# The two weighing products of an attention quad put next to each other, in front of the next unit's second turned part

### What does this kernel compute?

```python
z = einsum('bhqd,bhkd->bhqk', q_blk, k) * scale
log_beta = log_sigmoid(z)
log_keep = where(visible, log_beta - z, 0.0)
log_w = log_beta + cumsum(log_keep, axis=3, reverse=True) - log_keep
w = where(visible, exp(log_w), 0.0)
return einsum('bhqk,bhkd->bhqd', w, v)      # what the weighing products compute
```

### What was edited?

In `slot(U)` the single weighing product of the unit before, done in the slots with U mod 4 = 3 and 0, is taken out. In its place the slots with U mod 4 = 0 do both weighing products of the quad before, one behind the other, ahead of the second turned part. After the loop the last quad's two stand together, as before, with one call more.

```diff
@@ slot(U)
                 turn(U, 0)
                 if U + 3 < PAIRS * NU:
                     scores(U + 3)
+                if U and U % 4 == 0:
+                    weigh(U - 2)
+                    weigh(U - 1)
                 if parts > 1:
                     turn(U, 1)
-                if U and (U - 1) % 4 > 1:
-                    weigh(U - 1)
                 if parts > 2:
                     turn(U, 2)
@@ after the loop over the slots
+            weigh(PAIRS * NU - 2)
             weigh(PAIRS * NU - 1)
```

### What does the profiler show before the change?

How to read it: one execution, slowest core, us unless ns; L and a number is a source line. 1 busy time by engine, 2 the same in 40 slices (tenths; PEclk the granted TensorE clock), 3 DMA queues, 4 the chain that set the end, 5 groups by cost and what they waited for, 6 DMA issues and landing times. The chain is left out here.

```text
span 2826.3 us, 48664 instructions
## 1 busy us (share of the span) xinstructions
PE 2739.4 (97%) x19450; PEld 2504.9 (89%) x19450; DVE 1991.0 (70%) x2494; ACT 1073.0 (38%) x1938; POOL 1237.3 (44%) x1058
## 2 busy tenths in 40 slices
PE   8999998999999999999999999899999999999998
PEld 7999997888989999999998998788887888887886
DVE  6766535887468777777778444477747888888777
ACT  5222324554444323333434101467644333334333
POOL 3000024556155656565563000233324666665765
PEclk9999998999999999999999999999999999999999
DMA  4333332232302232234431335455420233335432
GB/s 130 91 90 84 91 126 87 93 100 73 96 7 87 98 113 88 97 128 156 158 125 56 140 102 173 137 117 118 94 60 17 99 106 100 104 109 186 164 130 90
DMA packets 215995, 298.40 MB, mean 106 GB/s; under 512 B 9915, under 2 KB 151372, under 8 KB 215772
## 3 DMA queue, kind: packets, MB, share of 16 engines
q1 hardware_dynamic: 205194, 257.01, 29.0%
q0 software_dynamic: 10368, 38.21, 4.0%
q10 hardware_dynamic: 210, 0.07, 0.0%
HBM read 212.08 MB, written 83.19 MB: 104 GB/s over the span
## 5 line engine op out<-in xcount | busy, mean ns | idle before, releaser
L2085 DVE TENSOR_TENSOR RL<-RAW,RH 128x512 fp32r<-128x512 f32 (+1 forms) x408 | 414.7, 1018 | 203.4 <-ACT RH L1496 202.2
L1496 ACT ACTIVATE RH<-RAW 128x512 fp32r<-128x512 f32 (+1 forms) x408 | 248.3, 616 | 666.2 <-POOL RAW L1123 241.2
L2777 PE MATMUL PS<-QP,RH 128*128 128x512 f32 x1584 | 489.6, 390 | 0.0
L2780 PE MATMUL PS<-QP,RH 128*128 128x260 f32 x1584 | 416.5, 284 | 0.0
L2779 PE MATMUL PS<-QP,RH 128*128 128x260 f32 x1584 | 416.5, 284 | 0.0
L2777 PEld LDWEIGHTS PS<-QP,RH 128*128 128x128 f32 x1584 | 298.6, 189 | 62.0
L2777 PE MATMUL PS<-QP,RL 128*128 128x512 f32 x792 | 310.1, 392 | 9.2 <-DVE RL L2085 6.0
L2779 PEld LDWEIGHTS PS<-QP,RH 128*128 128x128 f32 x1584 | 301.8, 191 | 0.0
L2780 PEld LDWEIGHTS PS<-QP,RH 128*128 128x128 f32 x1584 | 301.3, 190 | 0.0
L1123 POOL TENSOR_TENSOR RAW<-RAW 128x512 f32<-128x512 f32 (+1 forms) x136 | 208.5, 1534 | 153.4 <-DVE RL L2085 148.1
L2342 PE MATMUL PS<-YH,WL 128*128 128x348 f32 (+1 forms) x744 | 241.0, 324 | 3.1 <-DVE WL L1717 3.1
(11 more groups left out here) (375 smaller groups left out, 7016.9 us busy)
## 6 DMA issues: line engine op xcount, KB each, us to landing
RAW<-in_ffn_w_gate_up SPq DMA_DIRECT2D x44, 1024.0 KB, 5.2
s_in<-obuf POOLq DMA_DIRECT2D x32, 520.0 KB, 4.4
raw<-in_gdn_w_in SPq DMA_DIRECT2D x32, 512.0 KB, 4.1
RAW<-in_ffn_w_down SPq DMA_DIRECT2D x16, 1024.0 KB, 5.3
QF<-s_a SPq DMA_DIRECT2D x12, 1040.0 KB, 8.5
QF<-s_a SPq DMA_DIRECT2D x12, 1024.0 KB, 7.3
s_a<-ua SPq DMA_DIRECT2D x22, 520.0 KB, 2.8
s_a<-ua SPq DMA_DIRECT2D x22, 512.0 KB, 3.3
```

The source lines that it names most:

```text
L1496: act.activation(m.RH[n % m.ring][:, 0:kn, :], m.weight_block(p, i), ACT.Copy).then_inc(m.f_hi[0], 1)
L2085: dve.tensor_tensor(m.RL[n % m.ring][:, 0:kn, :], m.weight_block(p, i), m.RH[n % m.ring][:, 0:kn, :].bitcast(F32), ALU.subtract).then_inc( ...
L2777: done = pe.matmul(acc, w, x, start=first, stop=last)
L2780: done = pe.matmul(acc[:, 1, :], w, x[:, 1, :], start=first, stop=last)
```

### How fast was the old version?

| | us |
|---|---|
| median of three runs (lowest, highest) | 2825.72 (2825.02, 2827.98) |
| the profiled execution | 2828.04 |
| its span from first to last instruction | 2826.3 |
| granted TensorE clock, mean of the span | 0.988 |
| attention loop, from the first scores to the last weighing product | about 1782 to 2072 |
| 1900 to 1950: PE / PEld / DVE / ACT / POOL busy | 47.24 / 40.99 / 36.78 / 34.26 / 17.78 |
| 1950 to 2000: the same | 48.01 / 41.98 / 36.70 / 35.61 / 14.79 |
| granted clock in both stretches | 1.00 |
| scan of 1040, 912, 784, 656 elements, mean | 2.32, 2.06, 1.79, 1.52 |
| the two additions of biases for one half, mean | 0.55 and 0.28 |

### Did it help?

The edit cost 0.6% of the run time.

The changed kernel is slower: median 2844.9 us (2839.0 to 2845.1) against 2826.6 (2825.0 to 2828.0) for the kernel before on the same chip, a ratio of 1.006 with a 95% interval of 1.0042 to 1.0077. In a second comparison, with five runs of it and 21 of the kernel before, it took 2841.5 (2839.2 to 2843.8) against 2826.4 (2821.6 to 2830.2), 1.0054 (1.0041 to 1.0066). So it costs 15 to 18 us by these medians, where 11.9 was predicted.

What follows compares the result with a forecast made beforehand. The loop was taken as close to TensorE's own work, with short waits. Terms 5.0 (D) + 6.5 (A to C) - 0.25 (first pair) + 0.7 (last) gave 11.9 us, so 2837.6 us; forecast range 2833 to 2842, chance 0.60.

Steps and rivals of the forecast that it cites:

- A: Crossing from block 7 to block 6 (u4): stand for the scan, then ScalarE's late copies; +0.65 us a pair.
- B: Crossing from block 6 to 5 (u8): the scan ends late and TensorE stands 0.71 us; 0.52 more a pair.
- D: Crossing into the next pair (u0): 0.55 us stand for the scan, then u1 waits for a copy; 0.71 a pair.
- C: Crossing from block 5 to 4 (u12): scan ends early enough, no stand; -0.09 us a pair.
- VectorE on top: Forecast range 2842 to 2848 us for VectorE's delay added to the forecast; chance 0.08.
- First pair: Loop's first pair: an existing 0.77 us scan wait at u6 takes up A, B and C only save; -0.25.
- Price (b): ScalarE's copy of the next quad's first turn must wait for the long weighing product, holding its in-order queue; no separate size.
- Price (a): The next quad's first turn waits for its VectorE scan, formerly covered by the long weighing product; no separate size.
- Price (c): Without the short weighing product between them, turns follow at once and need copies not yet made; no separate size.
- Part of the stands: Rival: scan stands and ScalarE's delay overlap, each pair paying about 0.9 us; 2832 us, range 2829 to 2833, chance 0.17.
- Faster: Rival: form changes are saved and stands fall into existing waits; 6.2 us less, 2819.5, range 2817 to 2822, chance 0.09.
- Slower still, by VectorE: Rival: at pair start, bias addition delays u2's scan, adding 0.3 to 0.8 us in 7 pairs; 2840 to 2844.

Runs made afterwards that it cites:

- e3: The changed kernel with a third buffer for long units, so the first part's copy no longer waits for the long weighing product: 2839.4 us, ratio 1.0048.
- e5: The kernel before, with each long unit's scan run over half of its elements only: 2825.5 us, ratio 0.9998.
- e6: The changed kernel, with each long unit's scan run over half of its elements only: 2826.5 us, ratio 1.0000.
- e2: The kernel before with only the short weighing product moved ahead of the second turned part, the long one left in place: 2833.4 us, ratio 1.0025.
- e4: Against the kernel before, both weighing products together but ahead of the next quad's first turn: 2831.0 us, ratio 1.0021.
- e8: The changed kernel with ScalarE's copy of the last pair's result done after u3 instead of after u4: 2838.8 us, ratio 1.0046.

### Why was the prediction right, and where it was short?

**Direction and mechanism held.** The forecast was slower, by a stand for the scan at A, B and D and none at C, with a change of form saved. The trace shows the stands at these three places and not at C, the first copy held by the long product, u1's wait for a copy, and VectorE's wait at 1.64 where 1.6 was said. The period was to be 35.3 and is 35.73. The median of 2844.9 lies 2.9 above the 2833 to 2842 given to the forecast, in the stretch given to "VectorE on top", and 0.9 above the 2844 that closes the wider stretch. The second comparison's 2841.5 lies inside both. The forecast of 2837.6 is 4 to 7 us short.

**The sum, term by term (predicted, measured; us).** The prediction walked from turn to turn, so its terms have to be read there: from u1's first turn to u7's (A), to u9's (B), to u13's (C) and to the next u1's (D). D 0.71, 0.85. A 0.65, 0.81. B 0.52, 0.61. C -0.09, -0.07. (The table above splits the same 2.19 at the sigmoids, which puts part of D's growth at C.) First pair -0.25, +0.10 (at the sigmoids). Last pair 0.7, 0.8. The loop was to grow by 11.9 and grew by 14.9, by the table's split 7 x 0.83 + 6 x 1.37 + 0.1 + 0.8. In the steady pairs no term had the wrong cause and C was right; D, A and B were each 0.09 to 0.16 too small.

**The step that was mis-sized first: "the turn can follow some 0.06 later (as a turn follows a copy: 52.40 to 52.45)".** TensorE behind a scan of VectorE starts 0.15 after its end, at A, B and D alike (89.11 to 89.26, 62.16 to 62.31, 80.13 to 80.28). A hand-over from ScalarE was taken for one from VectorE. At three crossings that is 0.27 of the 0.40 per pair by which the sum was short, and by estimate 1.9 of the 3 us. The row to take was at hand: the first turn of u6 in the first pair waits for VectorE and starts at 16.97, and its scan, in the kernel before, ends at 14.75 + 2.07 = 16.82, the same 0.15:

```profile
1814.75 2.07 DVE L2236 TENSOR_TENSOR_SCAN PB<-PB 128x912 f32<-128x912 f32 x1
```

**The second: the copy behind the second part, at A and D.** Behind the stand TensorE itself did as forecast: from u4's first turn to u5's it is 3.62 (89.26 to 92.88), in the sum 3.63. Within that the way in and the two products took 0.07 less than the sum has (3.12 to the second part's start, for 3.19) and the second part's turns 0.06 more (0.50 for 0.44). ScalarE waits for just these turns. Its copy begins 0.70 after them at A (92.38 to 93.08, for 0.63 in the sum) and 0.59 at D (83.22 to 83.81, for 0.52). I read that as a lag after a change of form, but no run measured it by itself.

```profile
1992.88 0.44 PE L2858 MATMUL PS<-ident,PS 128*128 128x128 f32 x2
1993.08 0.19 ACT L1639 ACTIVATE PTb<-PS 16x32 f32<-16x32 f32 x1
```

**First pair: here the cause was wrong.** I let the 0.77 stand at u6 take up A, and B and C save 0.25. A was indeed taken up (its turns come 0.04 earlier by u7), and C saved 0.07. But B cost 0.15: u8's turn stood for its scan, which ends at 17.45 + 1.79 = 19.24, as in the steady pairs only less. In the kernel before, that scan ends at 17.56 + 1.79 = 19.35 and the long product follows at 19.47, so without the product in front and with the hand-over of 0.15 a short stand was to be foreseen.

```profile
1817.45 1.79 DVE L2236 TENSOR_TENSOR_SCAN PB<-PB 128x784 f32<-128x784 f32 x1
...
1819.38 0.63 PE L2858 MATMUL PS<-ident,PB 128*128 128x128 f32 x4 [0.18 <-DVE PB L2236]
```

**Price (b) was listed as one of three and is the smallest.** e3 puts the held copy at 0.12 of 2.19. The sum itself had not charged it at B, C and D, so this did no harm to the number. Price (a) is the one: 1.95 by e5 and e6. Price (c) is what I read in e2's +0.99 and e4's +0.79. The two are not simply added: at A the stand and the late copy are one delay, which both e6 and e8 remove for the greater part.

**The saving.** 0.20 per quad was the estimate for one way in and one way out. The trace shows the way out: the two products and what is between them take 2.32 at A of the changed kernel (90.06 to 92.38) against 1.99 + 0.46 = 2.45 apart, 0.13 where 0.10 was said. The way in has no row of its own; that TensorE's stretch came out at 3.62 for 3.63 speaks for the whole 0.20. The Trainium skill says that changing the tiling mode drains TensorE (TensorEngine Tiling (Array Packing), section Key Properties). The trace agrees in so far as a change of form costs some 0.10 us; it does not show a drain as such. The gain stayed far below the price of the place.

**The rivals.** "Part of the stands" (2832) fell: ScalarE's chain had no gap, and e8 shows that one has to be made to get A down. "Faster" fell: 6.2 us less were forecast and 15 to 18 more measured. "Slower still, by VectorE" (2840 to 2844) comes nearest to the measured time, but not by its mechanism. The scan of u2 follows the addition directly and ends at 83.02 + 2.32 = 85.34, and u2's turn starts at 85.48, so TensorE does arrive there just in time for it. From u1's turn to u2's it is 1.13, in the kernel before 1.05 (74.99 to 76.04): 0.08 a pair, 0.6 us in the loop, and no more, where 0.3 to 0.8 a pair were feared. That the median falls into this rival's stretch is chance.

**What stays open.** The hundredths after a change of form, what the saving is worth in a place where no copy follows, e4's growth at C and D, and which part of e6's remaining +0.24 is late copies: these were argued from rows and not taken apart by a run of their own.

### What carries over to other kernels?

A product that is ready early is cover, and its worth is that of the waits it hides, not its own ways in and out: before moving one, list which scan, which copy and which buffer come free behind it, and set 0.2 us of saved form against those. Read the lag of a hand-over from a row with the same two engines; one taken from another pair of engines was wrong by 0.09, three times per pair. Compare a forecast term by term at the rows from which it was worked out: split at other rows, one and the same growth seemed to refute C, which was right. And where an order loses by putting covers together, try spreading them: the move in the opposite direction won what this one lost in part.

### What did the runs show of the hardware?

- TensorE starts 0.15 us after the end of a VectorE scan that it waits for, in all 25 such waits of the changed loop, and 0.05 after a ScalarE copy (84.30 to 84.35).
- Going from full-width products to the two-halves form of the weighing product and back costs about 0.1 us each way; side by side the tail of one product and the start of the next are 0.09 apart (91.86 to 91.95).
- A product scan took 2.33 us for 1040 elements, 1.79 for 784 and 0.97 for 392, by estimate 2.1 ns per element and 0.15 us on top. Halving it changed nothing in a kernel in which it was covered.
- A GpSimd select of 128x128 takes 0.29 us alone and up to 2.2 us beside a scan of VectorE. The first row is one alone; the second starts 0.2 after the scan at 83.02 and ends 0.1 after it (GpSimd's spans in a profile are rough):

```profile
1980.81 0.29 POOL L1192 TENSOR_SCALAR_AFFINE_SELECT PB<-PB 128x128 f32<-128x128 f32 x1 [0.60 <-ACT PB L1628]
...
1983.23 2.20 POOL L1192 TENSOR_SCALAR_AFFINE_SELECT PS<-PS 128x128 f32<-128x128 f32 x1 [2.12 <-ACT PS L1628]
```
